# Attention without the choice of blocks for four query tiles, and first places computed within the third group's product

### What does this kernel compute?

```python
CMP_BLOCK, CMP_STRIDE, SLC_BLOCK, N_SEL, WINDOW, Q_BLOCK = 32, 16, 64, 8, 256, 128

def cmp_slc_chunk(q, pos, kc, vc, cmp_end, ksb, vsb, overlap):
    s = jnp.einsum('ntgrd,ncgd->ngrtc', qg, kc).astype(jnp.float32) * scale
    p_c = masked_probs(s, cmp_end[None, :] <= pos[:, None])
    o_c = jnp.einsum('ngrtc,ncgd->ntgrd', p_c.astype(vc.dtype), vc)
    imp = jnp.einsum('ngrtc,cs->ngts', p_c, overlap)
    forced = (j == 0) | (j == cur) | (j == cur - 1)
    score = jnp.where(j <= cur, jnp.where(forced, BIG, imp), -BIG)
    _, idx = lax.top_k(score, min(N_SEL, NS))
    kg = ksb[n_i, g_i, idx]
    vg = vsb[n_i, g_i, idx]
    mask = (kpos <= pos[None, None, :, None, None])
    p_s = masked_probs(s2, mask)
```

### Which lines change?

The first four tiles get no choice: no unit `n`, no sum, no mask, no copies, no shares; their mask rows stay zero, which selects all blocks. Removing the four `n` units turns the bank of every later unit, and the first values of a tile are no longer forced out before the transpose. In the decode stage, `dve_t_blocks` and `dve_t_places` go from group 3 to group 2, ahead of the gelu, and `pe_t_places` goes between the 56th and the 57th product of group 2. Three of the eight weight loads go from before the pairs' loop to behind the gather of pair 6.

```diff
+FIRST_CHOICE = 4
...
-    if qt + 1 < NT:
+    if FIRST_CHOICE <= qt + 1 < NT:
         out.append((qt + 1, 'n'))
...
-            if kt == 0 and g == 0:
+            if kt == 0 and g == 0 and qt >= FIRST_CHOICE:
                 e.wait_ge(P.act_c2.s, P.act_c2.at((l, 'n', qt)))
                 e.wait_ge(P.dve_c2.s, P.dve_c2.at((l, 'n', qt)))
...
-    e.tensor_tensor(IMPH[:, hs, :], oc[:, :, 65:97], ZR[:, 0, hs].unsqueeze(2).to_broadcast([128, 4, 32]),
-                    ALU.mult).then_inc(d.s, d.up())
+    if qt >= FIRST_CHOICE:
+        e.tensor_tensor(IMPH[:, hs, :], oc[:, :, 65:97], ZR[:, 0, hs].unsqueeze(2).to_broadcast([128, 4, 32]),
+                        ALU.mult).then_inc(d.s, d.up())
...
 def dve_c_choose(e, P, l, qt):
 
-    if qt >= NT:
+    if qt >= NT or qt < FIRST_CHOICE:
         return
...
-    if qt < 2:
+    if qt < FIRST_CHOICE + 2:
         e.wait_ge(P.pool_c2.s, P.pool_c2.at(('zero', l)))
...
 def dve_c_spread(e, P, l, qt):
-    if qt >= NT:
+    if qt >= NT or qt < FIRST_CHOICE:
         return
...
         for kc in range(5):
             pool_w_in(e, P, l + 1, kc)
-        e.wait_ge(P.pe_q.s, P.pe_q.at((l, 'pv', NG - 1)))
-        for kc in range(5, 8):
-            pool_w_in(e, P, l + 1, kc)
...
         if u + 4 < NU:
             pool_gather(e, P, l, 1, u + 4)
+        if u == 2 and l + 1 < DEPTH:
+            e.wait_ge(P.pe_q.s, P.pe_q.at((l, 'pv', NG - 1)))
+            for kc in range(5, 8):
+                pool_w_in(e, P, l + 1, kc)
...
     for c in range(32):
+        if G == 2 and c == 14:
+            pe_t_places(e, P, l, 0)
         j, r = divmod(c, 16)
...
             if s == 1 and G > 0:
-                if G == 3:
-                    pe_t_places(e, P, l, 0)
                 pe_q_attend(e, P, l, G - 1)
...
-            if s == 0 and G == 3:
-                dve_t_blocks(e, P, l, 0)
-            if s == 1 and G == 3:
-                dve_t_places(e, P, l, 0)
             if s == 1 and G > 0:
                 dve_q_keys(e, P, l, G - 1)
...
+        if G == 2:
+            dve_t_blocks(e, P, l, 0)
+            dve_t_places(e, P, l, 0)
         dve_q_hidden(e, P, l, G)
```

### What did one profiled run look like?

The page is one execution under the profiler, slowest core; times in us unless marked ns, Lnnn a source line. Parts: engine busy times, 40 slices in busy tenths (PEclk is TensorE's granted clock), DMA queues, the critical chain, the costliest instruction groups (busy, mean ns, idle before and its releaser), DMA issues.

```text
span 1645.0 us, 37130 instructions; the slowest of 8 cores (1625.4 to 1645.0 us)
## 1 busy us (share of the span) xinstructions
PE 1295.2 (79%) x11744; PEld 728.0 (44%) x11744; DVE 798.4 (49%) x2139; ACT 896.7 (55%) x1668; POOL 317.5 (19%) x460
## 2 busy tenths in 40 slices
PE   1588999859899997776256879998697999977665
PEld 0244454524455554564133434544243455545553
DVE  2254676556565533342034556765566654333432
ACT  2244665436688995443124545643466889944342
POOL 7423333400110001012013133333002100010110
PEclk9988999869999998877567999998699999978876
DMA  7933556524666643849923335456245656337473
GB/s 140 182 87 98 126 124 140 113 76 117 136 143 139 124 113 84 146 87 176 165 55 97 91 91 150 108 121 147 77 116 119 148 134 135 104 78 139 87 129 67
DMA packets 140291, 193.62 MB, mean 118 GB/s; under 512 B 49856, under 2 KB 115322, under 8 KB 133290
## 3 DMA queue, kind: packets, MB, share of 16 engines
q0 software_dynamic: 29888, 75.59, 28.2%
q1 hardware_dynamic: 110218, 115.67, 26.2%
HBM read 225.23 MB, written 51.31 MB: 168 GB/s over the span
## 4 chain that ended last, share of the span: by engine, by line
PE 60%; DVE 10%; DMA 9%; issue 8%; ACT 5%; POOL 3%; SPq 3%; DVEq 0%; another core or an unknown queue 0%; ACTq 0%; POOLq 0%
PE ps L783 11%; PE ps L1812 7%; PE ps L865 7%; PE ps L1843 6%; PE ps L1798 6%; PE ps L2182 4%; PE ps L2163 4%; DMA arena<-cache_win 3%; PE ps L1793 2%; PE ps L1800 2%; DMA arena<-cache_slc,arena 1%; PE ps L795 1%; PE ps L788 1%; DMA PW<-c_pw 1%; PE ps L1830 1%
## 5 line engine op out<-in xcount | busy, mean ns | idle before, releaser
L1890 ACT ACTIVATE arena<-ps 128x512 bf16<-128x512 f32 (+8 forms) x788 | 434.9, 597 | 100.3 <-PE ps L1843 45.5
L1843 PEld LDWEIGHTS ps<-VX,arena 128*128 128x128 bf16 x2896 | 164.2, 98 | 181.8 <-issue 128.3
L783 PE MATMUL ps<-arena 128*128 128x512 bf16 x896 | 209.7, 393 | 9.7 <-DVE arena L1182 5.0
L1843 PE MATMUL ps<-VX,arena 128*128 128x65 bf16 x2896 | 207.8, 195 | 8.0 <-ACT arena L1890 3.4
L1798 PE MATMUL ps<-arena,KA 128*128 128x512 bf16 x544 | 203.4, 379 | 0.1
L865 PE MATMUL ps<-arena 128*128 128x512 bf16 (+2 forms) x768 | 160.6, 368 | 20.4 <-SPq L242 9.6
L1812 PE MATMUL ps<-arena 128*128 128x512 bf16 x512 | 160.2, 386 | 4.7 <-DVE arena L2008 2.3
L783 PEld LDWEIGHTS ps<-arena 128*128 128x128 bf16 x896 | 88.2, 101 | 125.3 <-issue 34.6
L865 PEld LDWEIGHTS ps<-arena 128*128 128x128 bf16 x768 | 76.8, 101 | 98.2 <-issue 33.0
L2163 PE MATMUL ps<-identb,arena 128*128 128x128 bf16 x896 | 76.2, 257 | 32.3 <-ACT arena L2260 18.3
L2260 ACT COPY arena<-ps 128x1024 bf16<-128x1024 bf16 x64 | 63.6, 1011 | 65.4 <-PE ps L2163 65.0
(11 more groups left out here) (368 smaller groups left out, 2114.2 us busy)
## 6 DMA issues: line engine op xcount, KB each, us to landing
stage<-xp SPq DMA_DIRECT2D x16, 512.0 KB, 7.8
arena<-qT_d SPq DMA_DIRECT2D x128, 64.0 KB
arena<-xp SPq DMA_DIRECT2D x16, 512.0 KB
x<-arena SPq DMA_DIRECT2D x16, 512.0 KB
stage<-x SPq DMA_DIRECT2D x16, 512.0 KB, 4.5
arena<-x SPq DMA_DIRECT2D x16, 512.0 KB
y_p<-arena SPq DMA_DIRECT2D x16, 512.0 KB
win_s<-cache_win SPq DMA_DIRECT2D x32, 255.0 KB, 4.0
```

The costliest lines, as they stand in the source:

```text
L783: i = e.matmul(ps[:, 0:BW], P.WINB[:, kc, c0:c0 + 128], HT[:, kc, :], start=kc == 0, stop=kc == 7)
L1843: i = e.matmul(bank[:, h4 * 65:(h4 + 1) * 65], pt[:, h4 * 128:(h4 + 1) * 128], P.VX[:, kt, 1 if kind == 'w' else 0, g, :], start=first and ...
L1890: e.activation(P.PT[C_PT[u]][0:rows, :], P.PS[C_BANK[u]][0:rows, :], AF.Exp, scale=0.125).then_inc(a.s, a.up((l, 'exp') + u))
```

### How long did it take before?

| | |
|---|---|
| runs | 1648.04, 1655.85, 1674.19 us; median 1655.85 |
| profiled execution | 1646.45 us, span of its slowest core 1645.0 us |
| spans of the eight cores | 1625.4 to 1645.0 us, granted clock 0.889 to 0.896 |
| PE busy | 1295.2 us (79% of the span) |
| DVE / ACT / POOL busy | 798.4 / 896.7 / 317.5 us |
| moved by DMA | 193.62 MB, mean 118 GB/s |
| chain that ended last | PE 60%, DVE 10%, DMA 9%, issue 8%, ACT 5% |

### Did it help?

Change in run time: -2.8%.

| | before | changed |
|---|---|---|
| device time, median | 1665.02 us (4 runs) | 1605.89 us (4 runs: 1602.38 to 1610.13) |
| ratio of undisturbed runs | | **0.9722, 95% interval 0.9664 to 0.9781** |
| profiled execution | 1646.45 us | 1602.38 us |
| span of the slowest core | 1645.0 us | 1600.3 us |
| mean span of eight cores | 1634.8 us | 1592.5 us |

Two of the four runs of before, of 1674.19 and 1729.85 us, were disturbed and are not in the ratio, which therefore says more than the two medians.

What follows compares the result with a forecast made beforehand. VectorE's chains were taken to bound attention's start and decode group 3, a late-starting full DMA queue layer 0's selected blocks. Gains 22.0 + 6.0 + 2.5 = 30.5 us from a level of 1652 gave 1622 us, range 1608 to 1638.

Steps and rivals of the forecast that it cites:

- The two rounds at the start: Attention, first values to tile 1's first values: two rounds of 1.97 us, 3.9 in place of 9.3, 5.4 gained.
- The term put at nothing, the queries of tile 1: Start of attention: waiting for tile 1's query loads costs nothing; 3 us more would delay each layer's attention by 3 us.
- From tile 1's first values to the first output product: Attention, each layer: 18.6 us shrink to 15.8, walked at half clock, 2.8 us gained.
- The rival that the clock comes up too: Early attention: TensorE stays at full clock once the waits are gone; gain 35, time 1617 us; chance 0.17.
- Tiles 2 and 3: Attention: the stall at a tile's head goes; 1.5 and 0.8 us gained in layer 0, 2.5 and 0.8 in layer 1.
- The places on TensorE's path: Decode stage: moving the places to group 2 gains 2.0 to 2.5 us a layer, with 0.2 us of waiting.
- The queue in layer 0: Decode stage: gathers start at about 714.5, not 729; the later full queue starts 5.4 us earlier; 6 us taken.
- The term of 6 us: Layer 0's decode stage: total gain taken as 6 us, between 2 (TensorE's path alone) and 14.4 (the places' whole lead).
- the empty time: Layer 0's decode stage: DMA queue empty from about 739, after four gathers, until the weights at 748.
- The split of the loads: Layer 0's decode stage: three loads behind pairs 4 to 6 give little alone; pair 4's wait shortens, one before pair 7 appears.
- The level: Whole kernel: starting time taken as 1652 us, the middle between the lowest run and the median, 1655.85.
- within 2%: Whole kernel: measured time stays within 2%, or 33 us, of the kernel before; chance 0.62.

Runs made afterwards that it cites:

- FIRST_CHOICE = 2: The changed kernel with choices from tile 2 on, so only tiles 0 and 1 go without: ratio 0.9792 to the kernel before, gain 34.2 us.
- Experiment 2: The changed kernel with all eight weight loads together again ahead of pair 4's gather: ratio 0.9729; separately, with the places' product back in group 3: 0.9795.

### Why was the prediction right in its places and short in its sizes?

- **The two rounds at the start: right.** 1.98 and 1.97 us for 1.97. The term put at nothing, the queries of tile 1, was not quite nothing: TensorE waits for them for 0.6 to 1.5 us on four of the eight cores in layer 0 and on two in layer 1, and the first values come up to 1.1 us later behind the first scores than the 3.22 us of before. The slowest core, 1, has no such wait, and this lies ahead of the table's first landmark.
- **From tile 1's first values to the first output product: too small.** The step that failed is "I walked the units in order at half clock and came to 15.8: 2.8 us gained". It took 12.9. The rival that the clock comes up too named the cause, but gave it 1 us for tiles 0 and 1 where it is 2.4 to 2.9 a layer, and a chance of 0.17. The row that decides was in the trace: TensorE stood still for 5.11 us before tile 1's transpose, and in that wait the clock fell, while I had read only tile 0's 3.67 and took the mean of 0.65 for a state of the whole stretch. It was a sequence: half, up at 347, down in the wait, half again.
- **Tiles 2 and 3: right.** 2.4 and 3.0 us for 2.3 and 3.3, with no idle time of size at their heads, and given back by FIRST_CHOICE = 2.
- **The places on TensorE's path: right in kind.** The product waits for nothing (0.2 us were allowed), and layer 1's stage is 3.6 us shorter, for 2.5, within the grain of the table.
- **The queue in layer 0: right mechanism, half the size.** The term of 6 us was 11.6 (223.8 to 212.1 us from the last choice to pair 7, means of eight cores). The lead of the first gather was 15.0 (issued 121.6 and 106.6 us after the last choice on the cores shown), for 14.4. The mis-sized number is the empty time, 9 us from 739 to 748, of which 5 to 6 were there. The weights were issued 3.7 us earlier (140.5 to 136.8 us after the last choice), where I had "about 1.4 earlier"; and the four gathers, two of them issued only at 713.41 and 716.37, kept the engines full for 24.3 us, not 22.4. A last 2 us are a shorter full time, 98.2 to 96.1 us by stretches of 2 us; why is open. Experiment 2 shows the term by itself: the places alone are worth 14 us in all, for 8.5.
- **The split of the loads: right.** Nothing beside the early places, and the wait moved as described, but it stands before the window of group 3 (14.20 us) and not before pair 7.
- **The level.** 1652 was taken between the lowest run and the median; the sets behind the experiments had 1644 to 1647. The chance for "within 2%" was the greater since my sum, 30.5, was just below 33; both mis-sized terms went the same way.

### What carries over to other kernels?

Read a mean clock between 0.5 and 1 as a sequence, and look for the idle time ahead of its fall: behind a wait of 5.1 us here the work took 2.6 to 3.6 us more for the clock, and with the wait that part goes too. For a full DMA queue, write down when it starts, when it is empty and when its last needed transfer lands; an earlier start counts less the empty time, and reordering what is ahead of the last needed transfer gives nothing, while moving loads behind it shortened the stage by 12 us for three and by 21 for six here. What is moved must then be done before the next point at which all engines meet: GpSimd came to the barrier only when its own loads had landed, and the last three loads moved gained too little to be told. And take the size of a transfer from the same view as the rate by which it is divided.

### What did the runs show of the hardware?

Twenty-eight products that compute nothing, put into two waits of the kernel before in each layer, made it 7.1 us faster (4 to 10); eight in the first wait alone did nothing that the timing can tell. At the start of attention TensorE's clock stayed up through the changed kernel's short waits (0.5 to 1.3 us, from 342.8 to 364), and in the kernel before fell in one of 5.1 us. Moving 2.4 MB of loads behind the last gather brought that gather 10.6 us forward (pair 7 from 212.1 to 201.5 us after the last choice), of the 14.4 us that these bytes take at 165 GB/s. GpSimd's drain ahead of a barrier lasts until 1.5 us after the last packet of its queue, on all eight cores: with six loads issued last it ends 27.4 us after pair 7's transposes begin, with an empty queue 4.4 us after (means). The Trainium skill ("DMA: Bandwidth & Descriptors", Two DMAs through the same engine are not ordered) says that within one queue of one DMA engine descriptors start in order; by that rule a load issued ahead of a gather holds it up, and one behind it does not; the runs agree in the main: pair 7 moved with what was issued ahead of it (212 us, 201.5 and 191.9 us after the last choice, with eight, five and two loads ahead), and not with the order among those; but the 0.3 to 0.7 MB of later loads that went ahead of the gather's end show that it is no strict order over the 16 engines together.
